# The last gelu's stores on two queues, its load on ScalarE's queue, and the first S5 tables loaded later

## The edit

The eight stores of the last gelu are split: ScalarE issues those with even `t`, SyncE those with odd `t`, after it has issued the load of `out` 5. The load of all gelu values moves from SyncE (at `out` 2) to ScalarE, after the emptying of `sz` 3, and with it the wait for all stores. The last gelu with its stores stands ahead of the emptying of `sz` 1 instead of behind it. The store of the S5 states and the load of `xr` move from `out` 3 to `out` 8 in SyncE's list. The first load of the S5 tables (`Wc` and eight parts of `Tz`) moves from `az` 2 to `cc` 0.

```diff
+        def store_gelu(eng, f, ts):
+            for t in ts:
+                eng.dma_start(gS5[f].rearrange("(h c) (i n) -> i c h n", h=8, i=LC)[t],
+                              T1[16 * t:16 * t + 16, :, :]).then_inc(gelu_out, 16)
...
@@ sync
-                if here == ("az", 2, 1):
+                if here == ("cc", 0, 1):
                     load_toeplitz(0)
...
-                if here == ("out", 2, 0):
-                    sp.wait_ge(gelu_out, 4 * LC * 16)
-                    sp.dma_start(gl[:, :, :], gS5.rearrange("f p n -> p f n")).then_inc(gl_in, 16)
-                if here == ("out", 3, 0):
+                if here == ("out", 5, 0):
+                    sp.wait_ge(t1_done, 8)
+                    store_gelu(sp, 3, range(1, LC, 2))
+                if here == ("out", 8, 0):
                     sp.wait_ge(fo_done, 4)
                     sp.dma_start(s5_out, FO[:, :, :, :]).then_inc(stored, 16)
...
@@ scalar, s5_gelu
                 act.wait_ge(t1_done, 2 * f + 2)
-                for t in range(LC):
-                    act.dma_start(gS5[f].rearrange("(h c) (i n) -> i c h n", h=8, i=LC)[t],
-                                  T1[16 * t:16 * t + 16, :, :]).then_inc(gelu_out, 16)
+                store_gelu(act, f, range(LC) if f < 3 else range(0, LC, 2))
...
@@ scalar, after the heavy tiles
             evac_light(("sz", 0))
             store_heavy(WITH_BAND[-1])
             s5_kept(3)
+            s5_gelu(3)
             evac_light(("sz", 1))
-            s5_gelu(3)
             band_front(0)
             evac_light(("sz", 2))
             band_turned(0)
             evac_light(("sz", 3))
+            act.wait_ge(gelu_out, 4 * LC * 16)
+            act.dma_start(gl[:, :, :], gS5.rearrange("f p n -> p f n")).then_inc(gl_in, 16)
 
             act.wait_ge(sv_mm, 1)
             fn(vnew[:, :], X[0:DT, 4], ACT.Copy).then_inc(spt_done, 1)
```

## The computation

```
u = rmsnorm(x) @ w_in                      # 2048 -> 15 * 512 + 8 columns
A: chunk-band softmax attention            # aq ak av az
B: mLSTM matrix memory                     # mq mk mv mo mz and gates
C: short gated convolution                 # cb cc cx cz
D: S5 state space, then a GLU              # su sz
   y = C_re x_re - C_im x_im + D_skip * u
   y = gelu(y)
   y = y * sigmoid(y @ w_glu + b_glu)
x += concat(silu(z_g) * mixer_g) @ w_out
y_out = rmsnorm(x)
```

## The kernel as it stood

| | |
|---|---|
| median of 3 executions | 745.41 us (744.96 to 767.36) |
| profiled execution: its own time | 750.43 us |
| its span on the slowest core (core 6) | 748.2 us |
| spans of the eight cores | 738.3 to 748.2 us |
| granted clock of TensorE on the eight cores | 0.989 to 0.995 |
| busy: PE / PEld | 719.6 us (96%) / 692.4 us (93%) |
| busy: DVE / ACT / POOL | 278.0 (37%) / 203.4 (27%) / 170.6 us (23%) |
| moved by DMA | 133.97 MB, mean 179 GB/s |
| chain that ended last, by engine | PE 78%, DMA 10%, ACT 3%, SPq 3%, ACTq 2%, DVE 2% |

### Profiler output for the unedited kernel

One profiled execution on the slowest core, in us unless ns is written; L12 is line 12 of the kernel. 1 busy time (PEld: TensorE's weight loads), 2 busy tenths in 40 slices (PEclk: granted clock), 3 DMA queues, 4 the chain that ended last, 5 costly groups with the idle time before them and its releaser, 6 DMA issues.

```text
span 748.2 us, 12584 instructions; the slowest of 8 cores (738.3 to 748.2 us)
## 1 busy us (share of the span) xinstructions
PE 719.6 (96%) x5374; PEld 692.4 (93%) x5374; DVE 278.0 (37%) x641; ACT 203.4 (27%) x365; POOL 170.6 (23%) x154
## 2 busy tenths in 40 slices
PE   7999999999999999999998999999989998899895
PEld 6889899999999999999998899999989998798795
DVE  4730482008932995930023107016025051333302
ACT  5776623122120130120112211121211212533223
POOL 1001372221241232221100323342612613000011
PEclk9999999999999999999999999999989999999998
DMA  8999623443535428552299553796684749899451
GB/s 228 302 291 293 169 104 88 143 129 79 141 89 148 142 84 230 124 158 85 60 286 298 169 170 92 226 239 182 188 195 142 199 134 297 260 296 341 130 168 63
DMA packets 54666, 133.97 MB, mean 179 GB/s; under 512 B 13844, under 2 KB 23188, under 8 KB 54068
## 3 DMA queue, kind: packets, MB, share of 16 engines
q1 hardware_dynamic: 37636, 112.93, 52.0%
q10 hardware_dynamic: 16976, 20.26, 9.5%
HBM read 119.24 MB, written 15.95 MB: 181 GB/s over the span
## 4 chain that ended last, share of the span: by engine, by line
PE 78%; DMA 10%; ACT 3%; SPq 3%; ACTq 2%; DVE 2%; issue 1%; DVEq 0%
PE G L712 19%; PE G L729 15%; PE G L730 15%; PE G L731 15%; PE G L1132 6%; DMA xt<-x_tok 4%; DMA xs<-x_tok 3%; ACTq L1329 2%; DMA wr<-w_all 1%; SPq L489 1%; DMA abias<-bias_p 1%; PE X L926 1%; PE X L842 1%; SPq L483 1%; ACT xs L1184 1%
## 5 line engine op out<-in xcount | busy, mean ns | idle before, releaser
L729 PE MATMUL G<-xhi,wparts 128*128 128x400 f32 (+2 forms) x832 | 269.8, 324 | 2.7 <-ACT su_ev L1220 1.3
L730 PE MATMUL G<-xlo,wparts 128*128 128x400 f32 (+2 forms) x832 | 266.0, 320 | 0.0
L731 PE MATMUL G<-xhi,wparts 128*128 128x400 f32 (+2 forms) x832 | 266.0, 320 | 0.0
L729 PEld LDWEIGHTS G<-xhi,wparts 128*128 128x128 f32 x832 | 158.0, 190 | 9.1 <-ACT su_ev L1220 1.6
L730 PEld LDWEIGHTS G<-xlo,wparts 128*128 128x128 f32 x832 | 158.1, 190 | 0.0
L731 PEld LDWEIGHTS G<-xhi,wparts 128*128 128x128 f32 x832 | 157.9, 190 | 0.0
L630 POOL TENSOR_TENSOR wparts<-wr,wparts 128x1024 fp32r<-128x1024 f32 x34 | 83.5, 2457 | 248.0 <-ACT wparts L1192 248.0
L712 PE MATMUL G<-xs,wr 128*128 128x144 f32 (+1 forms) x928 | 119.0, 286 | 1.4 <-DMA wr<-w_all 1.4
L712 PEld LDWEIGHTS G<-xs,wr 128*128 128x128 f32 x928 | 116.6, 189 | 2.5 <-DMA wr<-w_all 1.6
L1192 ACT ACTIVATE wparts<-wr 128x1024 fp32r<-128x1024 f32 x37 | 39.1, 1057 | 128.8 <-PE G L731 122.3
L1874 DVE TENSOR_TENSOR Vt<-X,E 128x768 f32<-128x768 f32 x4 | 3.8, 958 | 132.1 <-PE X L926 132.1
(11 more groups left out here) (391 smaller groups left out, 800.3 us busy)
## 6 DMA issues: line engine op xcount, KB each, us to landing
wr<-w_all SPq DMA_DIRECT2D x107, 512.0 KB, 6.2
w_mid<-w_all SPq DMA_DIRECT2D x28, 512.0 KB, 9.2
w_late<-w_all SPq DMA_DIRECT2D x16, 512.0 KB, 8.9
xt<-x_tok SPq DMA_DIRECT2D x9, 512.0 KB, 11.9
xraw<-x SPq DMA_DIRECT2D x4, 800.0 KB, 21.7
xraw<-x SPq DMA_DIRECT2D x8, 384.0 KB, 9.9
xs<-x_tok SPq DMA_DIRECT2D x5, 512.0 KB, 12.9
abias<-bias_p ACTq DMA_DIRECT2D x4, 640.0 KB, 8.5
```

What stands on the lines that cost most here:

```text
L729: mm(o, whi[:, kh, k % 8], xhi[r][:, k], start=(k == 0), stop=False)
L730: mm(o, whi[:, kh, k % 8], xlo[r][:, k], start=False, stop=False)
L731: return mm(o, wlo[:, kh, k % 8], xhi[r][:, k], start=False, stop=(k == KT - 1))
```

## Measured

New time over old: 1.0125, so slower.

The changed kernel is slower: ratio to the kernel before 1.0125, 95% interval 1.0093 to 1.0157, which is 9.3 us on 745.41 us. Its profiled execution took 756.42 us, with a span of 754.2 us on the slowest core (core 3) and of 746.3 to 754.2 us on all cores, at a granted clock of 0.983 to 0.989. (All ratios leave out executions in which one die ran at a lower clock; the plain medians hold some of them.)

The account below looks back on a forecast made before the run. TensorE, busy 96% of the span, was taken as the bound. Tables -1.4 us, the gelu's 4.8 us more than given back by ScalarE's wait (+0.5), some chance of earlier landing: 744.0 us, range 739.5 to 748.0.

Parts of the forecast that it names:

- The gains: At the S5 tables about 1.4 us, and at the first band softmax about 4.8 us, given back later by ScalarE's wait.
- The tables: First S5 table load moved beside a heavy tile: a light tile's 1.45 us weight wait goes, about -1.4 us.
- The gelu ahead of one evacuation: Last gelu one tile earlier: bank free at tile end, band softmax ready near 640.2 instead of 644.98, about 4.8 us won.
- the landing of SyncE's four stores: SyncE's half of the last gelu's stores, awaited by ScalarE ahead of vnew, land near 652 us; transposes start near 656.
- a backlog read off one load: SyncE's queue ahead of the stores: a 2 KB load took 18.1 us; three more 512 KB weight loads add about 4.5.
- its own two terms: For the stores' landing: 18.1 us for a load in SyncE's queue, about 4.5 us for three more weight loads.
- the way to a slower kernel: SyncE's stores land at 656 us, TensorE stands some 9 us at the stream's transposes, time 749 us; over 2% slower: 0.01.

## Looking back

### Why the prediction was wrong

The prediction gave 744.0 us (739.5 to 748.0), hardly changed; the kernel became 1.25% slower, 9.3 us.

**The gains were read rightly.** The tables were to give 1.4 us: moved alone they gave a ratio of 0.9980, 1.5 us, and no core waits for those weights any more. The gelu ahead of one evacuation was to free TensorE's bank and bring the band softmax forward: the 2.03 us wait went, the 3.34 us wait became 0.41 us, and the early gelu alone, all eight stores still on ScalarE, gave 0.9968, 2.4 us.

**The step that failed is the landing of SyncE's four stores.** The prediction placed it near 652 us on the slowest core of before, 26 us after `sz` 0 was emptied: a backlog read off one load (18.1 us to land) and 4.5 us for 1.5 MB more at 350 GB/s. The last store landed 36.0 us after that point on the slowest core, and at a median of 35.3 us over the cores, where the stores of the kernel before had landed at 27.3 us. On the slowest core SyncE began to issue them 14.1 us after `sz` 0 was emptied and was done 9.4 us later; on all cores it needed 9.3 to 10.7 us for four of them, where ScalarE issued four in 1.9 to 2.4 us. The prediction had a term for the backlog ahead of the stores and none for these issues. Its backlog was too short as well: it counted three weight loads between the load of the GLU bias and the stores, and there are four. From the issue of the bias load at 631.11 us its own two terms make 22.6 us, which is 653.7 and not 652; the changed kernel took 655.16 - 626.01 = 29.15 us from that issue to the landing. Why SyncE's issues took so long no run shows; issued four weight loads earlier, the same four took it 3.2 to 6.4 us. The mechanism, ScalarE waiting ahead of the copy of vnew (the stream's new values) and TensorE standing at the stream's transposes, was named as the way to a slower kernel, with a landing at 656 us, 9 us of idle time and 749 us; it came about later still, with 8.1 to 14.6 us of idle time.

**The main cause of the loss**, shown for half of it, is that the gelu's way through DRAM became part of SyncE's stream of loads. Half of the stores stood in SyncE's queue behind weight, cache and GLU loads: they landed 8 us later than before, ScalarE stood 18.75 us for them on the slowest core, and TensorE 11.88 us. With all eight stores back on ScalarE and nothing else changed the ratio fell from 1.0125 to 1.0062, the wait to 3.8 us or less. The other half went when SyncE's wait for the stores at `out` 2 and the place of `xr` (the core's own frames of x) were put back too: 0.9981. The wait's place on ScalarE wasn't the cause: moved behind the stream's attention, the idle time reappeared at the GLU products, up to 16.4 us on a core, and the kernel took 1.0165.

The Trainium skill, DMA: Bandwidth & Descriptors, section Queues, rings and completion order, says that SyncE and ScalarE each have one row of rings on the same 16 engines, that an engine takes descriptors of a ring in order, and that it turns in a round between the rows it has work for. By that rule a small store behind megabytes of SyncE's loads waits for them, and one on ScalarE's row does not: the traces agree, 17.3 against 9.7 us for the same 9 KB, the slower ones issued some 10 us later. With SyncE's stores issued only 2 to 5 us behind ScalarE's it was 15.0 to 18.6 us against 8.0 to 10.3 us.

**The prediction had no term for the load that follows.** It took gl, the load that brings the gelu back, to cost nothing beyond the wait. Before, SyncE waited for the stores itself, which kept its further loads back, and gl landed in 4.1 to 6.2 us. Freed of that wait, SyncE kept issuing; gl took 11.4 to 14.5 us in the changed kernel, and 13.7 to 15.4 us with the stores on ScalarE, where TensorE stood 2.6 to 4.9 us for it. Holding SyncE again doesn't bring the short flight back by itself: with gl still issued by ScalarE, beside the loads that SyncE then releases, it took 7.2 to 14.3 us, and issued by SyncE ahead of them 3.3 to 5.6 us. In the changed kernel itself this wait is short (1.0 to 2.4 us on five cores, none on three), since most of the flight hides behind work that is late already.

**It had no term for TensorE's clock either.** On the slowest core the granted clock was 1.00 before the waits and fell behind them. Busy time of each engine in stretches of this core, with the clock near the end of the row:

```profile
600.00:640.00 40.00, 37.47 (x335) 35.77 (x335) 17.29 (x40) 13.53 (x23) 7.95 (x18) 1.00 0.80 230
640.00:660.00 20.00, 8.12 (x56) 5.99 (x55) 2.07 (x4) 2.70 (x4) 0.00 (x0) 0.67 0.98 300
660.00:664.20 4.20, 4.20 (x23) 4.03 (x24) 0.00 (x0) 0.75 (x2) 0.00 (x0) 0.54 0.91 359
```

Of the two levels, 2.4 and 1.2 GHz, 0.54 is nearly all the lower one. From the stream's transposes to the products with the value cache TensorE took 664.08 - 659.11 = 4.97 us, where the kernel before took 658.09 - 655.49 = 2.60 us for the same work; and after the 2.12 us wait for the value cache the work took 644.12 - 639.89 = 4.23 us instead of 652.55 - 649.89 = 2.66 us. The granted clock in these stretches was 0.52 and 0.60, against 1.00 before. Together 3.9 us beside the waits. The Trainium skill, TensorE: Matmul & The Clock Gate, section Part 1: The HAM clock gate, says that an idle TensorE goes to 1.2 GHz and that activity brings 2.4 GHz back; the trace agrees, with 0.67 and 0.54 in the stretch of the long wait and behind it.

**The sum on the slowest core** (core 6 before, core 3 after). From the emptying of `sz` 0 to the second band's transposes the kernel before took 667.51 - 625.76 = 41.75 us, the changed one 673.50 - 619.19 = 54.31 us: 12.6 us more. The rows give 11.9 for the stores, 2.1 for the value cache, which TensorE now reached before it had landed, 3.9 for the clock, and less 2.0 and 2.9 for the two gains: 13.0. Over all cores the GLU products start 11.1 us later after `sz` 0 (medians, 37.4 and 48.5 us). What came ahead of that stretch gave back a part: `sz` 0 was emptied at a median of 617.2 us before and of 613.9 us after, and at 615.0 us with the tables alone moved. The whole is 9.3 us by the ratio.

**What stays open.** With the stores on ScalarE there is still a loss of 0.6%. Putting back SyncE's wait alone left 1.0046, putting back that wait and the place of `xr` gave 0.9981, still above the 0.995 that the two gains, 0.9980 and 0.9968 alone, would make together. With SyncE held, the late `xr` is what costs: VectorE stood 0.3 to 5.2 us for it, and putting it back took the ratio from 1.0046 to 0.9981. In the changed kernel no core waits for `xr`, so its place costs there only by its share of the DMA engines, if at all; `xr` moved back without the wait wasn't tried, and how the second half of the loss divides between the unheld loads and ScalarE's wait isn't settled. The stores, issued 3.6 us earlier, land only 1.4 us earlier (25.9 against 27.3 us) when SyncE is free, 3.1 us earlier (24.2) with the early gelu alone, and not at all earlier (27.4 and 27.5) in the two kernels with all stores on ScalarE, SyncE held and `xr` late. This isn't explained by these runs. The place of `xr` can't be the reason, as SyncE issues it only after the stores have landed; up to that moment these kernels differ from the one with the early gelu alone only in the place of the S5 tables, whose move by itself left the landing at 28.3 us. The tables were never put back in the changed kernel, so that they gain 1.5 us there too isn't shown.

### What to carry to other kernels

A small transfer that someone waits for can land late behind a prefetch stream, however idle the engine that issues it: look at what the nearest small transfer of that queue took from issue to landing, and at how long the issues themselves take there. A wait that looks like a mere stall of the prefetcher may be what keeps the DMA engines free for the next urgent transfer; before it is taken away, cost the urgent load with the engines full, not with its old duration, and if the wait stays, let the urgent load stand ahead of what it releases. A transfer moved back in a list is only free as long as nothing else, a wait ahead of it above all, moves it further: with SyncE held, the same place for `xr` cost 0.6%.

### What the runs showed of the hardware that was not expected

Four stores of 9 KB took SyncE 9.3 to 10.7 us to issue in the changed kernel and 3.2 to 6.4 us with four weight loads less ahead of them, against 1.9 to 2.4 us on ScalarE for the four that it issues 6 to 10 us ahead of them in the changed kernel. The same 288 KB load took 3.3 to 5.6 us at the head of SyncE's released loads and 7.2 to 14.3 us beside them from ScalarE. A TensorE wait of 3.40 us was followed by 32 products in 7.15 us at a granted clock of 0.57, against 4.08 us before; with the stores issued early by SyncE, 4.19 us followed a wait of 2.57 us. So a wait of a few microseconds can be followed by nearly as much again in the clock, and not every one is.
